# Hybrid decoder layer: the causal convolution of the first pass as matmuls with diagonal weights

**Profile.** The page is one execution under the profiler, slowest core; times in us unless marked ns, Lnnn a source line. Parts: engine busy times, 40 slices in busy tenths (PEclk is TensorE's granted clock), DMA queues, the critical chain, the costliest instruction groups (busy, mean ns, idle before and its releaser), DMA issues. The chain is left out here.

```text
span 1521.0 us, 34565 instructions; the slowest of 8 cores (1513.0 to 1521.0 us)
## 1 busy us (share of the span) xinstructions
PE 1342.9 (88%) x11182; PEld 771.8 (51%) x11336; DVE 815.8 (54%) x2253; ACT 963.7 (63%) x1647; POOL 320.5 (21%) x464
## 2 busy tenths in 40 slices
PE   3686689988589999899998999989997898999997
PEld 2343355555355566555665556545554444444453
DVE  2889477899454333643235532355323565666664
ACT  4676478887256777567775767756787544444442
POOL 6643078888300001000010000010001100000000
PEclk9988799999799999999999999999999999999999
DMA  9852000032000003000030000030003613333423
GB/s 208 216 139 70 1 2 2 2 36 22 2 2 2 1 2 29 2 2 2 2 29 2 2 1 2 2 29 2 2 2 29 125 52 118 107 129 126 137 84 111
DMA packets 72572, 69.66 MB, mean 46 GB/s; under 512 B 30288, under 2 KB 64208, under 8 KB 72400
## 3 DMA queue, kind: packets, MB, share of 16 engines
q1 hardware_dynamic: 39120, 52.34, 10.8%
q0 software_dynamic: 33280, 15.10, 8.5%
HBM read 65.75 MB, written 16.78 MB: 54 GB/s over the span
## 5 line engine op out<-in xcount | busy, mean ns | idle before, releaser
L1105 ACT ACTIVATE pt<-psw 128x1024 bf16<-128x1024 f32 (+1 forms) x576 | 510.2, 963 | 180.3 <-PE psw L1043 177.4
L1060 PE MATMUL psw<-V,pt 128*128 128x129 bf16 x4224 | 344.0, 222 | 11.9 <-DVE osb L1158 6.2
L1060 PEld LDWEIGHTS psw<-V,pt 128*128 128x128 bf16 x4224 | 242.5, 98 | 136.6 <-issue 131.3
L1043 PE MATMUL psw<-qd,shared 64*128 64x512 bf16 (+3 forms) x1152 | 214.8, 367 | 6.2 <-ACT pt L1105 2.6
L995 POOL TENSOR_TENSOR dsm<-dsm,dmhalf 128x4 f32<-128x4 f32 x32 | 32.3, 1010 | 726.4 <-DVE dsm L1185 726.4
L1021 PE MATMUL psw<-hT,shared 128*128 128x512 bf16 x688 | 167.2, 382 | 16.6 <-POOL V L992 6.5
L367 PE MATMUL psw<-hT,wm_bf 128*128 128x512 bf16 x488 | 129.5, 407 | 13.7 <-ACT zs L629 5.3
L1346 PE MATMUL psw<-hT,shared 128*128 128x512 bf16 x484 | 117.7, 386 | 4.0 <-PEq L936 1.7
L1021 PEld LDWEIGHTS psw<-hT,shared 128*128 128x128 bf16 x768 | 71.2, 98 | 83.1 <-issue 14.9
L1043 PEld LDWEIGHTS psw<-qd,shared 64*128 64x128 bf16 x1152 | 59.4, 92 | 97.6 <-issue 50.7
L1215 DVE TENSOR_TENSOR pt<-pt,mask_bf 128x256 bf16<-128x256 bf16 x128 | 37.0, 289 | 103.2 <-ACT pt L1105 102.8
(11 more groups left out here) (201 smaller groups left out, 2093.3 us busy)
## 6 DMA issues: line engine op xcount, KB each, us to landing
hT<-x SPq DMA_DIRECT2D x32, 512.0 KB, 6.1
out<-hT SPq DMA_DIRECT2D x32, 512.0 KB, 3.3
shared<-w_in POOLq DMA_DIRECT2D x24, 256.0 KB, 7.2
kT<-x SPq DMA_DIRECT2D x9, 512.0 KB, 6.4
zs<-x SPq DMA_DIRECT2D x8, 512.0 KB, 6.6
scr<-x SPq DMA_DIRECT2D x8, 512.0 KB, 6.5
vc<-x SPq DMA_DIRECT2D x7, 512.0 KB, 6.5
shared<-w_kv POOLq DMA_DIRECT2D x8, 256.0 KB, 8.6
```

The costliest lines, as they stand in the source:

```text
L1043: x = pe.matmul(pair(s)[:, m, f:512], lhsT=keys(h, kb * 128, 128)[r, :], rhs=qdb[(8 * h + g) % NQ][r, f:512], start=True, stop=True, skip_ ...
L1060: x = pe.matmul(ps[4 + a // 3][:, (a % 3) * 129:(a % 3 + 1) * 129], lhsT=ptb[s % NP][:, m, t * 128:(t + 1) * 128], rhs=V1b[h % 2][:, kb, : ...
L1105: act.activation(out=ptb[s % NP][:, :, f:512], in_=pair(s)[:, :, f:512], func=AF.Exp).then_inc(d_exp, 1)
```

**Starting point.**

| what | value |
|---|---|
| time, median of 3 runs | 1521.72 us (1520.54 to 1525.84) |
| profiled execution, slowest of 8 cores | span 1521.0 us |
| PE busy, whole span | 1342.9 us (88%) |
| VectorE busy, whole span | 815.8 us (54%) |
| ScalarE busy, whole span | 963.7 us (63%) |
| mean granted TensorE clock, this core | 0.964 |
| moved by DMA in the first four slices of 38 us | 208, 216, 139, 70 GB/s |

**Task.**

```python
def causal_depthwise_conv(x, w, b):          # CONV_WIDTH = 4
    y = lax.conv_general_dilated(x, w[:, None, :], window_strides=(1,),
                                 padding=[(CONV_WIDTH - 1, 0)],
                                 dimension_numbers=('NWC', 'WIO', 'NWC'),
                                 feature_group_count=x.shape[-1])
    return y + b
...
        h = rmsnorm(x, norm_g[l])                       # x: 8 x 4096 x 1024
        proj = h @ w_in[l]                              # 1024 -> 4608
        x_m, o_m, z_m, q_d, k_d, v_d, z_d, q_c, z_c = _split_cols(proj, IN_WIDTHS)
        x_cv = jax.nn.silu(causal_depthwise_conv(x_m, conv_w[l], conv_b[l]))
        q = jnp.einsum('bshd,hde->bshe', xch, wq_m[l])  # xch: x_cv as 4 heads of 128
        k = jnp.einsum('bshd,hde->bshe', xch, wk_m[l])
        v = jnp.einsum('bshd,hde->bshe', xmh, wv_m[l])  # xmh: x_m as 4 heads of 128
        gates = (qkv @ w_if[l] + b_if[l])
        ...                                             # mLSTM over chunks of 128 tokens
        ...                                             # differential attention, memory attention
        x = x + jnp.concatenate([y_m, y_d, y_c], axis=-1) @ w_out[l]
    return rmsnorm(x, final_g)
```

**Change tried.** VectorE builds, once, 16 diagonal 128x128 matrices in bf16, one for each head and tap. TensorE then computes the convolution of a unit as four accumulating 512-column matmuls of these matrices against the kept x_m, shifted by one column each. They go into the same three rotating banks, one slot after the unit's projection. VectorE copies x_m out of the projection's bank, in place of ScalarE. ScalarE reads SiLU straight from the convolution's bank, with the convolution's bias. The gates come one slot earlier, and the pass has one slot less.

```diff
-    FIRST, LAST = -7, NU + 8
+    FIRST, LAST = -7, NU + 7
@@ order of the rotating banks
         if i < NU:
             order += [("xm", i)]
+        if 1 <= i <= NU:
+            order += [("cv", i - 1)]
@@
-        caccb = [zsb[0][:].rearrange("p h t -> p (h t)").bitcast(F32)[:, 512 * i:512 * (i + 1)] for i in range(2)]
+        cdiag = zsb[0][:].rearrange("p h t -> p (h t)").rearrange("p (i e) -> p i e", e=128)
@@ TensorE
+            def convolve(n):
+                b, h = n // 4, n % 4
+                if n == 0:
+                    pe.wait_ge(m_diag, 1)
+                    pe.wait_ge(m_halo, 1)
+                ready(("xm", n))
+                o = take(("cv", n))
+                for j in range(4):
+                    m = pe.matmul(o[:], lhsT=cdiag[:, 4 * h + j, :], rhs=xmy[:, h, xcol(b * 512 + j - 3, 512)], start=j == 0,
+                                  stop=j == 3, skip_group_check=True)
+                m.then_inc(m_rot, 1)
@@
+                if 1 <= i <= NU:
+                    convolve(i - 1)
...
-                if 7 <= i < NU + 7:
-                    gates((i - 7) // 4, (i - 7) % 4)
+                if 6 <= i < NU + 6:
+                    gates((i - 6) // 4, (i - 6) % 4)
@@ ScalarE
-            def silu_conv(b, h):
-                n = 4 * b + h
-                act.wait_ge(m_conv, 3 * n + 3)
-                act.activation(out=xcv[:, h, b * 512:(b + 1) * 512], in_=caccb[n % 2][:], func=AF.Silu).then_inc(m_xcv, 1)
+            def silu_conv(n):
+                b, h = n // 4, n % 4
+                act.wait_ge(m_rot, use[("cv", n)] + 1)
+                act.activation(out=xcv[:, h, b * 512:(b + 1) * 512], in_=bank(("cv", n))[:], func=AF.Silu,
+                               bias=part[:, CONVB + h:CONVB + h + 1]).then_inc(freed(("cv", n)), 1)
@@
-                if 1 <= i <= NU:
-                    n = i - 1
-                    b, h = n // 4, n % 4
-                    act.wait_ge(m_rot, use[("xm", n)] + 1)
-                    act.copy(out=xmy[:, h, xcol(b * 512, 512)], in_=bank(("xm", n))[:])
-                if 3 <= i <= NU + 2:
-                    silu_conv((i - 3) // 4, (i - 3) % 4)
-                if 1 <= i <= NU:
-                    if n >= 2:
-                        act.wait_ge(m_xcv, n - 1)
-                    act.activation(out=caccb[n % 2][:], in_=bank(("xm", n))[:], func=AF.Identity,
-                                   scale=part[:, CONVW + 4 * h + 3:CONVW + 4 * h + 4],
-                                   bias=part[:, CONVB + h:CONVB + h + 1]).then_inc(freed(("xm", n)), 1)
+                if 2 <= i <= NU + 1:
+                    silu_conv(i - 2)
@@ VectorE
+            dve.tensor_tensor(out=cdiag, in0=ident.unsqueeze(1).to_broadcast([128, 16, 128]),
+                              in1=part[:, CONVW:CONVW + 16].unsqueeze(2).to_broadcast([128, 16, 128]),
+                              op=ALU.mult).then_inc(m_diag, 1)
@@
-            def taps(n):
+            def keep_x(n):
                 b, h = n // 4, n % 4
-                ca = caccb[n % 2]
-                dve.wait_ge(freed(("xm", n)), nth(("xm", n)))
-                for j in range(3):
-                    if j >= 1:
-                        dve.wait_ge(m_conv, 3 * n + j)
-                    dve.scalar_tensor_tensor(out=ca[:], in0=xmy[:, h, xcol(b * 512 + j - 3, 512)],
-                                             scalar=part[:, CONVW + 4 * h + j:CONVW + 4 * h + j + 1], in1=ca[:],
-                                             op0=ALU.mult, op1=ALU.add).then_inc(m_conv, 1)
+                dve.wait_ge(m_rot, use[("xm", n)] + 1)
+                dve.tensor_copy(out=xmy[:, h, xcol(b * 512, 512)], in_=bank(("xm", n))[:]).then_inc(freed(("xm", n)), 1)
@@
-                if 2 <= i <= NU + 1:
-                    taps(i - 2)
+                if 0 <= i < NU:
+                    keep_x(i)
...
-                if i >= 11 and (i - 11) % 4 == 0 and (i - 11) // 4 < NB:
-                    gate_rows((i - 11) // 4)
+                if i >= 10 and (i - 10) % 4 == 0 and (i - 10) // 4 < NB:
+                    gate_rows((i - 10) // 4)
```

More of the change, by code:

```diff
@@ L128, in mlstm_stage @@
     m_free = [sem("m_free%d" % i) for i in range(NR)]
-    m_conv, m_xcv = sem("m_conv"), sem("m_xcv")
+    m_diag = sem("m_diag")
     m_kv = sem("m_kv")
@@ L372, in front_block @@
                 cols = slice(b * 512, (b + 1) * 512)
-                pe.wait_ge(m_xcv, 4 * b + h + 1)
+                ready(("cv", 4 * b + h))
                 o = take(("q", 4 * b + h))
@@ L512, in gates @@
                     ready(("xm", 4 * b + 1))
-                    pe.wait_ge(m_xcv, 4 * b + 4)
+                    for h in range(4):
+                        ready(("cv", 4 * b + h))
                     if b == 0:
@@ L615, in square @@
                 act.activation(out=rs(k), in_=ss(k), func=AF.Identity, bias=EPS).then_inc(n_ms, 1)
-            act.wait_ge(m_halo, 1)
             for i in range(FIRST, LAST):
-                if 1 <= i <= NU:
-                    n = i - 1
-                    b, h = n // 4, n % 4
-                    act.wait_ge(m_rot, use[("xm", n)] + 1)
-                    act.copy(out=xmy[:, h, xcol(b * 512, 512)], in_=bank(("xm", n))[:])
-                if 3 <= i <= NU + 2:
-                    silu_conv((i - 3) // 4, (i - 3) % 4)
-                if 1 <= i <= NU:
-                    if n >= 2:
-                        act.wait_ge(m_xcv, n - 1)
-                    act.activation(out=caccb[n % 2][:], in_=bank(("xm", n))[:], func=AF.Identity,
-                                   scale=part[:, CONVW + 4 * h + 3:CONVW + 4 * h + 4],
-                                   bias=part[:, CONVB + h:CONVB + h + 1]).then_inc(freed(("xm", n)), 1)
+                if 2 <= i <= NU + 1:
+                    silu_conv(i - 2)
                 if i - 1 in MEM_AT and MEM_AT[i - 1][0] == "km":
@@ L664, in front_out @@
                 evac(("o", c), tgb[c % 3][:].rearrange("p h d -> p (h d)"), AF.Tanh, 0.5)
-            act.wait_ge(m_xcv, 4 * NB)
             act.wait_ge(g_v, 3)
```

**Forecast.** VectorE was taken to bound the first pass, TensorE after the change. Savings of 13 and 4 us, less 5 us for loads and 2 us for clock, net 10 us: 1512 us predicted, between 1505 and 1518.5.

**After the run.** The edit saved 1.0% of the run time.

The kernel takes 1509.46 us (median) beside 1522.29 us for the kernel before, a ratio of 0.9896 with a 95% interval of 0.9883 to 0.991; by this ratio it is 16 us less. In a second set, beside other runs of the kernel before (1523.86 us), it took 1507.87 us, ratio 0.9895 (0.9878 to 0.9911). Two things can't be understood without this: an execution in which one die's four cores show a lower granted clock than the other's takes longer and is left out of the ratios (here 1568.02 and 1620.48 us, beside 1505.27, 1505.63 and 1509.46 us), and in most executions of one experiment (the late gates) pairs of cores at a clock of 0.95 to 0.96, where the others had 0.97 to 0.98, took some 20 us longer.

The account below looks back on a forecast made before the run.

Parts of the forecast that it names:

- the pass would turn from VectorE to TensorE: First pass: VectorE falls from 3.7 to 1.9 us a slot, TensorE rises to 3.3 us and becomes the bound.
- The saving of 0.4 us in a slot: First pass: slots shrink from 3.7 to 3.3 us at full clock, 13 us over 33 slots.
- 4 us of stalls and the shorter end: First pass: another 4 us saved in stalls on VectorE's chain and at the end.
- The end of the pass was forecast shorter: End of first pass: shorter as gates and copy come a slot earlier; part of 4 us that includes stalls.
- the loads hold the first slots at their old pace: First slots: weights load beside x at over 200 GB/s, DMA keeps the old pace, some 5 us of gain lost.
- The 2 us for a clock that is not full: First pass: a clock not full all the time takes perhaps 2 us of the gain.
- the strongest way to the other side: First pass: clock keeps falling to 0.50; at mean 0.8 slots cost 4.1 us, kernel 1528 us; slower given 0.07.
- the gain goes through to the end: Behind the first pass: nothing changes, each stage waits for the one before, so the 10 us reach the end.
- the two losses: First pass: some 5 us lost to DMA in the first slots and perhaps 2 us to a clock not full.

Follow-up runs that it names:

- the late gates: The kernel after, with the gates and their copy put back one slot later; median 1524.74 us, ratio to the kernel before 1.0002.

**Why the prediction was right.**

The main cause is the one forecast. VectorE's three taps for each unit set the pace of the first pass, and the change takes them away. With one tap of three left out of the kernel before and nothing else changed, it took 1503.88 us beside 1522.16 us, ratio 0.9874, no less of a gain than the whole change gives (1509.46 us, 0.9896). With four matmuls added for each unit of the kernel before, of the size of the diagonal ones, and the taps still on VectorE it took 1526.2 us, ratio 1.0039: TensorE then has the same work as after the change, and some 17 us lie between the two. VectorE's busy time in the pass fell from 110.81 to 57.35 us, and the pass on the profiled core ended at 149.2 in place of 167.2 us.

Predicted were 1512 us in a range of 1505 to 1518.5 us, faster. Step by step:

- That the pass would turn from VectorE to TensorE held. TensorE's slot was forecast at 2.37 + 0.95 = 3.3 us and measured at 3.24 us, with the four diagonal matmuls at 0.87 us in place of 0.95. With one of them in place of four, units followed each other every 2.73 us on average in the steady part, so TensorE is the bound there.
- The saving of 0.4 us in a slot, 13 us in all, put the old slot at 1.22 + 2.45 = 3.7 us. That is too long: the tile's row and that of the taps overlap by 0.08 to 0.09 us at either end, and an undisturbed slot ran from 106.92 to 110.42 us in the timeline before, 3.50 us. Against 3.24 us it leaves 0.26 us, 8 us over 32 slots. The average slot of 3.9 us was longer by things that the sum had only as 4 us of stalls and the shorter end.
- Part of those things was not seen: taps that took up to twice their time. They lay between 734 and 1617 ns; with their accumulators in PSUM all 96 lay between 745 and 757 ns, and the kernel gained 4 us (ratio 0.9969), of which a part may come from two operations of ScalarE that got 0.03 us shorter each. The Trainium skill, page "SBUF — State Buffer", section "Who interferes with whom", says that a VectorE instruction with two SBUF inputs contends with a GpSimd instruction that reads SBUF. The traces agree: the doubled taps ran beside GpSimd's normalisation, which itself stretched from 1117 to 1577 ns in one place, and neither happened with one input in PSUM or in the kernel after. The change gets this for nothing, since VectorE's copy has one input, in PSUM; its 32 copies took 691 to 692 ns.
- The end of the pass was forecast shorter because gates and copy come a slot earlier. It was shorter, by 3.6 us from the last x_m on, but for another reason. With the gates of the kernel after put back one slot, the last copy came at 149.2 us in the median of the cores, as without that edit (148.7 and 151.0 us). What the end lost is its last taps, of which six in a row took 4.82 us in the kernel before; with one tap of three left out this stretch took 5.8 us in place of 7.6 us.
- The forecast had the loads hold the first slots at their old pace, a loss of 5 us. The limit was right and the pace wrong. From unit 2 to unit 8 the pass took 25.0 us, against 19.4 us for six slots of 3.24 us, while from 45 to 60 us DMA moved 253 to 278 GB/s and TensorE was busy 3.3 to 3.9 of 5 us. With one diagonal matmul in place of four these slots got no shorter (27.2 us), at 0.97 of DMA's time and 238 GB/s. But the kernel before had lost still more there: it took 28.4 us, so these slots gained 3.3 us where the forecast had no gain.
- The 2 us for a clock that is not full were not lost: it was 1.00 from 38 to 149 us, against 0.84 before, and TensorE hardly waits for VectorE in the middle of the pass any more. This also answers the strongest way to the other side, a mean clock of 0.8 and 1528 us. One stretch at half clock in the kernel before came behind one in which TensorE waited on VectorE's chain (busy 2.58 and 2.55 of 5 us in the windows at 70 and 75 us, with a clock of 1.00 and then 0.59, followed by 0.50 at 80 us), and when the taps went, so did such stretches. More clock with the taps still in place gave nothing net: with the added matmuls it was 0.95 in the pass, and the kernel was no faster, while with one tap left out it was 0.93 and the kernel gained 18 us.
- That the gain goes through to the end held. From the last gates' copy to the end the median core took 1352.8 us before and 1349.1 and 1350.9 us after, in two profiles.

In sum the pass was to give 10 us, and gave 12 to 15 us on the median core. The direction, the main mechanism and the range held, the range narrowly: the two shortest executions took 1505.27 and 1505.63 us, beside a lower bound of 1505 us. Several sizes did not hold: the slot was taken 0.2 us too long, the two losses were not there, and taps that GpSimd made longer, which nobody had counted, made up for the rest. That the sum came out so close is in part luck. How the gain divides between shorter slots, long taps, ScalarE's relief and the end of half clock is not settled, as these overlap: leaving one tap out raised the clock as well (0.93), and ScalarE's relief by itself was not tried.

**What to carry to other kernels.**

When an engine sets the pace, take its slot from start to start in an undisturbed stretch and set it against the average over the stage; the difference (here 3.50 and 3.9 us) is a second gain, or a second problem, with a cause of its own. Work moved to TensorE is cheap where it stands waiting, and here the full clock came with it (1.00 against 0.84), but work added there without relieving the engine that it waits for only cost (ratio 1.0039). If VectorE shares a stage with GpSimd, look at the maximum of each instruction's duration beside its median: operands in PSUM took the long ones away.

**What the runs showed of the hardware that was not expected.**

- A VectorE multiply-add over 128x512 with two SBUF operands took 734 to 1617 ns beside GpSimd's work. With the accumulator in PSUM, f32 read and written there, it took 745 to 757 ns, so PSUM cost it next to nothing in the median (754 against 750 ns).
- With four added matmuls a slot the granted clock of the pass was 0.95, against 0.84 without them and 1.00 in the kernel after. TensorE still waited for VectorE there (10.8 us for the copies of the gates alone, 17.9 us in the kernel before).
- Eight cores that run the same program without traffic between them ended the first pass between 161.4 and 167.2 us in one execution of the kernel before, so the slowest core alone shows a larger gain in the pass (18.0 us) than the median of the eight (14.7 us).
